# Interleaving the two kinds of key and value tiles in the dilated layer's buffer attention

### Which function is being tuned?

```python
DIL_PAIRS = ((128, 1), (512, 4), (2048, 16))

def _dilated_gather(q, k_all, v_all, q_idx, d, span):
    idx = q_idx[:, None] - d * jnp.arange(span + 1)[None, :]
    ...
    kg = k_all[:, idx]
    vg = v_all[:, idx]
    s = jnp.einsum('nqhd,nqkhd->nqhk', q, kg).astype(f32) * ATTN_SCALE
    s = jnp.where(valid[None, :, None, :], s, -jnp.inf)
    m = jnp.max(s, axis=-1)
    pr = jnp.exp(s - m[..., None])
    den = jnp.sum(pr, axis=-1)
    o = jnp.einsum('nqhk,nqkhd->nqhd', pr, vg.astype(f32)) / den[..., None]
    return m, den, o

def _mix_branches(stats):
    ...
    wt = den * jnp.exp(m - jnp.max(m, axis=0))
    return jnp.sum(wt[..., None] * o, axis=0) / jnp.sum(wt, axis=0)[..., None]
```

### What does the change do?

The ten tiles of a sequence are loaded and processed in the order 6, 0, 1, 7, 2, 3, 8, 4, 9, 5, where 0 to 5 are the older tiles and 6 to 9 the whole ones. The table of log counts is built in the same order. The same holds for keys and values; the FoX layer's page loads are untouched.

```diff
+DIL_ORDER = (6, 0, 1, 7, 2, 3, 8, 4, 9, 5)
+
+
 def dilated_keys():
 
     early = (np.arange(96)[:, None] * 16 + np.arange(8)[None, :]).reshape(6, P)
-    return np.concatenate([early, 1536 + np.arange(512).reshape(4, P)])
+    return np.concatenate([early, 1536 + np.arange(512).reshape(4, P)])[list(DIL_ORDER)]
...
                 early = src.rearrange("b (g r) n -> b g r n", r=16)
 
                 def load(eng, n, dst, done):
-                    seq, tile = divmod(n, DILT)
+                    seq, at = divmod(n, DILT)
+                    tile = DIL_ORDER[at]
                     if tile < 6:
                         a = early[seq:seq + 1, tile * 16:(tile + 1) * 16, 0:8, :].rearrange("a g r n -> (a g) r n")
                     else:
```

### What did one profiled run look like?

One profiled execution on the slowest core, in us unless ns is written; L12 is line 12 of the kernel. 1 busy time (PEld: TensorE's weight loads), 2 busy tenths in 40 slices (PEclk: granted clock), 3 DMA queues, 4 the chain that ended last, 5 costly groups with the idle time before them and its releaser, 6 DMA issues. The chain is left out here.

```text
span 2820.9 us, 65313 instructions
## 1 busy us (share of the span) xinstructions
PE 2321.4 (82%) x26469; PEld 1798.4 (64%) x26469; DVE 1428.8 (51%) x2240; ACT 873.0 (31%) x1579; POOL 368.2 (13%) x566
## 2 busy tenths in 40 slices
PE   5787688886777699679999979958777768899998
PEld 3664567775553588357777757734566646677776
DVE  1325577776244654764532252257666655554223
ACT  1424444443113122233332232206433323333122
POOL 0002133433000000001110000033211111111000
PEclk9897888897786798689999989989887968999999
DMA  8211699997346200112323322260699951232331
GB/s 263 56 51 35 187 352 352 354 361 268 107 147 236 49 4 3 40 53 80 90 79 90 89 65 83 82 213 34 161 295 287 294 177 46 75 89 82 91 89 56
DMA packets 309813, 392.26 MB, mean 139 GB/s; under 512 B 26645, under 2 KB 227808, under 8 KB 309562
## 3 DMA queue, kind: packets, MB, share of 16 engines
q1 hardware_dynamic: 277274, 278.62, 31.9%
q0 software_dynamic: 32288, 110.12, 11.8%
HBM read 377.98 MB, written 10.70 MB: 138 GB/s over the span
## 5 line engine op out<-in xcount | busy, mean ns | idle before, releaser
L751 PE MATMUL bank<-yT,WH 128*128 128x288 f16 x3200 | 531.9, 289 | 44.5 <-DVE yT L611 34.1
L804 DVE SCALAR_TENSOR_TENSOR WL<-wring,WH 128x1024 f16<-128x1024 f32 x194 | 255.6, 1321 | 290.6 <-ACT WH L784 290.6
L751 PEld LDWEIGHTS bank<-yT,WH 128*128 128x128 f16 x3200 | 316.0, 99 | 130.5 <-issue 38.3
L1244 DVE TENSOR_TENSOR KL<-bank,KH 128x512 f16<-128x512 f32 x416 | 283.2, 688 | 192.0 <-ACT KH L1220 182.7
L1139 PE MATMUL bank<-cst,kslot 128*128 128x128 f32 x1664 | 302.9, 311 | 79.9 <-DMA kslot<-in_cache_fox_k 43.3
L1220 ACT CAST KH<-bank 128x512 f16<-128x512 f32 x416 | 242.4, 585 | 385.5 <-PE bank L1139 385.5
L751 PE MATMUL bank<-uT,WH 128*128 128x288 f16 x2048 | 338.1, 288 | 11.0 <-DVE WL L804 11.0
L751 PE MATMUL bank<-yT,WL 128*128 128x288 f16 x1600 | 331.8, 289 | 0.0
L784 ACT ACTIVATE WH<-wring 128x1024 f16<-128x1024 f32 x194 | 203.4, 1053 | 302.4 <-PE bank L751 221.4
L1139 PEld LDWEIGHTS bank<-cst,kslot 128*128 128x128 f32 x1664 | 198.3, 155 | 108.2 <-DMA kslot<-in_cache_fox_k 51.7
L751 PEld LDWEIGHTS bank<-uT,WH 128*128 128x128 f16 x2048 | 201.6, 99 | 63.7 <-issue 11.6
(11 more groups left out here) (408 smaller groups left out, 3632.4 us busy)
## 6 DMA issues: line engine op xcount, KB each, us to landing
kslot<-in_cache_fox_k SPq DMA_DIRECT2D x256, 256.0 KB, 5.3
vslot<-in_cache_fox_v POOLq DMA_DIRECT2D x256, 256.0 KB, 5.4
wring<-in_ada_w SPq DMA_DIRECT2D x96, 512.0 KB, 5.0
kslot<-in_state_dil_k SPq DMA_DIRECT2D x80, 512.0 KB, 10.4
vslot<-in_state_dil_v POOLq DMA_DIRECT2D x80, 512.0 KB, 14.9
wring<-in_mlp_up SPq DMA_DIRECT2D x64, 512.0 KB, 4.1
wring<-in_mlp_down SPq DMA_DIRECT2D x64, 512.0 KB, 3.9
wring<-in_ev_w_in SPq DMA_DIRECT2D x26, 512.0 KB, 3.8
```

The lines of the kernel that those rows point to most:

```text
L751: last = nc.tensor.matmul(bank[b + h][:, 0:HALF], w[s % 2][:, c, :], x[:, s % parts * KC + c, h * HALF:(h + 1) * HALF], start=(s % parts = ...
L804: nc.vector.scalar_tensor_tensor(WL[s % 2][:, :, :], w[:, :, :], WSCALE, WH[s % 2][:, :, :], ALU.mult, ALU.subtract).then_inc(w_free, 1)
L1244: nc.vector.tensor_tensor(KL[i][:, :], turned[n % NT][:, :], KH[i][:, :], ALU.subtract).then_inc(lo_out, 1)
```

### How long did it take before?

| | before |
|---|---|
| median of 3 runs | 2824.38 us |
| profiled execution, own time | 2822.57 us |
| its span | 2820.9 us |
| mean granted TensorE clock | 0.883 |
| TensorE matmul busy | 2321.4 us (82%) |
| VectorE busy | 1428.8 us (51%) |
| ScalarE busy | 873.0 us (31%) |
| GpSimd busy | 368.2 us (13%) |
| moved | 392.26 MB, mean 139 GB/s |

### What was predicted before the run?

Transfers filling the key and value rings were taken to bound the dilated layer's stage. No change, 16 us of conflict relief and 3 to 5 us of filled dips were weighed to about 9 us off: 2815 us, range 2795 to 2830.

### What happened to the run time?

Slower: a run takes 1.3% more time than it did.

The kernel after took 2857.4 us (median of 4 runs, 2842.28 to 2865.99) and the kernel before, on the same chip, 2821.95 us: a ratio of 1.0128, 95% interval 1.009 to 1.0166. That lies outside the predicted range of 2795 to 2830 us.

A forecast was written before the change was run, and what follows sets the result against it.

The forecast's parts named there:

- The transfers set the pace of this stage.: Dilated layer's sample-group attention, about 285 of 2821 us: transfers filling the key and value rings bound it, not TensorE.
- The 29 us of TensorE work: In the same stage, TensorE was put at about 29 us of work in each sequence's 36 us.
- The older tiles cost more time per byte.: Dilated layer's loads: 12 older tiles at 250 GB/s take 25 us a sequence, 8 whole ones at 408 take 10.
- The time per byte belongs to each tile, so that a mix adds up to the same sum and nothing moves: Dilated layer's reordered loads: engine time per byte stays with each tile, no change; within 0.5% was given 0.54.
- two windows at 302 and 316 GB/s: Windows beside a fast phase in the kernel before, read as resembling a half-and-half mix at 314 GB/s.
- If older tiles conflict with each other, mixing relieves it by 16 us.: Dilated layer's loads: 310 GB/s in place of 290 saves 2 us a sequence, 16 us over eight.
- Some of the dips fill, 3 to 5 us.: Same stage: steadier supply fills dips in DMA share, such as 0.85 and 0.86 after the values run out; 3 to 5 us.
- The strongest way to slower: Four-slot key ring outruns TensorE while values wait for the maximum; DMA idle 1 to 2 us a sequence; slower: 0.09.

### Why was the prediction wrong?

The main cause of the 35 us: a load of older rows runs slowly, and it slows every other load that is in flight with it. Before the change the four whole-row tiles of a sequence (128 consecutive rows each) came one behind the other, and by the pace of the rings the keys' four met the values' four. For 7 to 8 us of each 36 us only such tiles were in flight, their packets took 163 ns, and the stage moved over 380 GB/s, up to 410 in a window of 5 us. In the mean of the stage a whole-row packet took 179 ns. Spread among older tiles, it took 236 ns, and no window of 5 us from 2060 to 2180 us reached 300 GB/s. The packets of the stage then take 327.7 in place of 290.2 us of the sixteen engines' time, 37 us more, with the engines' idle time unchanged at 12 us.

Step by step:

- **The transfers set the pace of this stage.** Right. The DMA share went from 0.98 to 1.00 while the rate fell from 281 to 255 GB/s, and the time went up with it. With older tiles read as one list of every second row, which is not slow, the same order took 2784.5 us. The 29 us of TensorE work set against each sequence's 36 are nearer 27 by the 215 busy us of 285, which changes nothing in the argument.
- **The older tiles cost more time per byte.** Right as a reading: 258 ns a packet in the mean of the older tiles, 163 ns where only whole-row tiles were in flight.
- **The time per byte belongs to each tile, so that a mix adds up to the same sum and nothing moves; this was the likeliest case.** This is the step that failed. The cost belongs to what is in flight together. With whole-row tiles left out altogether and ten older ones read, the kernel took 2861.4 us, which cannot be told from the change's 2857.4, and its mean packet 254 ns against 256: in the mix, four whole-row tiles of ten gained nothing over none. The prediction leaned on two windows at 302 and 316 GB/s beside a fast one, near the 314 it gave for an even mix (250 and 408 GB/s make 310). They were not samples of a mix but of one kind followed by the other: in the window at 302 GB/s older tiles were in flight for the first 2 us and whole-row tiles alone for most of the rest, and over all sequences the key packets of the last older tile took 253 ns in the mean, those of the two whole-row tiles behind it 206 and 170. Where the two kinds really alternate, as after the change, the windows of 5 us from 2080 to 2180 us read 239 to 297 GB/s.
- **If older tiles conflict with each other, mixing relieves it by 16 us.** Wrong in sign, and it is the largest term of the 9 us by which 2815 lay under the old time. Mixing spread the slowness, and the older packets themselves rose from 258 to 269 ns.
- **Some of the dips fill, 3 to 5 us.** This did not happen either: the idle time of the DMA engines in the stage was 12.0 us before and 12.4 after.
- **The strongest way to slower: key tiles outrun TensorE and leave the DMA engines idle, 2836 us.** The side was right and the mechanism was not the one at work here, as the idle time did not grow. It is real in another order: with the four whole-row tiles first in each sequence, the packets kept most of their speed (300.5 us of engine time), the DMA engines idled 33 us, and the kernel took 2841.0 us.

Two causes for the slow packets were tried, both with the older tiles reading other rows. Moving the groups of eight rows from 64 to 36 KB apart in the spread order left mean packets of 257 to 260 ns and 2854.4 us, so the power-of-two pitch is not it. The Trainium skill, page DMA: Bandwidth & Descriptors, section Latency and other measured facts, reports copies between HBM tensors that, against a pitch of 512 KiB, lose about a fifth of their rate at a row pitch of 2 MiB and half at 4 and 8 MiB, and get it back at 4 MiB with 4 KiB of padding. Here a group pitch off the powers of two, 36 KB, brought nothing back, and no run tries such large pitches. Reading every second row as one list of 128 rows, with the same bytes and packets, gave 173 to 174 ns in the mean (179 for the tiles so read) and 2784.5 us, so gaps are not it either. What remains is the form: the slow loads describe their source by two levels, 16 groups of 8 rows, and the fast ones by one of 128. This rests on exclusion: no run reads the same rows in both forms, and a part that the choice of rows plays stays open. That this form changes how the rows are dealt out to the sixteen DMA engines was not tried, and the trace has no record of it.

That a load of keys can slow a load of values was shown with the keys alone in the spread order: the value queue's last four tiles went from 178 to 214 ns a packet with their own order unchanged (192 ns beside whole-row keys, 245 beside older ones), and the kernel took 2845.7 us. The Trainium skill, page DMA: Bandwidth & Descriptors, section Issuing engines are not separate DMA queues, says that transfers issued from different engines run on the same 16 DMA engines and interleave there. This trace agrees: the packets of the two queues together fill 290.2 of 302.2 us on 16 engines, and the order of one changes the packet times of the other.

And the order by itself: with one-level loads it took 2784.5 us spread and 2774.0 us in blocks, intervals overlapping, where with two-level loads it was 2857.4 and 2822.0. The two traces with one-level loads have the same 264 us from first to last packet. The loss needs the slow loads; how much of the 10.6 us between the two medians is real stays open.

### What carries over to other kernels?

When two kinds of transfer run at different rates, do not reckon a mix by adding each one's time: look for a window in which both are truly in flight, or expect the slower kind's pace, and keep the fast kind together, in all queues at the same time. Before reordering around a slow transfer, ask why it is slow; here loads of the same size in one-level form, though of other rows, took 48 us off the old order, more than any reordering tried here moved. A DMA share of 1 says that the engines are occupied, not that they move what they could, so read the GB/s beside it.

### What did the hardware show that was not expected?

- Two loads of 128 rows of 4 KB, the same packets and bytes, ran at 163 to 175 ns a packet with a one-level source, and at 253 to 255 ns where every tile's source was 16 groups of 8 rows. Mixed with whole-row tiles, the grouped ones took 269 ns with groups 64 KB apart and 268 ns at 36 KB.
- A mix runs at nearly the pace of its slow part: with six such tiles of ten, spread out, the mean packet took 254 to 258 ns, with ten of ten 253 to 255.
- A gap of 4 KB behind each 4 KB row cost little or nothing: windows with such tiles in flight read 401 to 415 GB/s, and in the mean their packets took 179 to 182 ns beside 164 to 165 for whole rows.
